# Routing a mixture of experts from residuals that are not yet scaled, and one PSUM bank for each scatter piece

**Trace summary.** One profiled execution on the slowest core, in us unless ns is written; L12 is line 12 of the kernel. 1 busy time (PEld: TensorE's weight loads), 2 busy tenths in 40 slices (PEclk: granted clock), 3 DMA queues, 4 the chain that ended last, 5 costly groups with the idle time before them and its releaser, 6 DMA issues.

```text
span 1830.1 us, 28785 instructions
## 1 busy us (share of the span) xinstructions
PE 1640.8 (90%) x11594; PEld 1524.2 (83%) x11594; DVE 1284.1 (70%) x1471; ACT 946.8 (52%) x980; POOL 735.8 (40%) x239
## 2 busy tenths in 40 slices
PE   3898999799997889999799996899987998898986
PEld 3887989799996879989799995798887877787875
DVE  7599565565556598574565557846985897978977
ACT  5536544444444637455444444454533675665754
POOL 0543436200000544436200000342343698988984
PEclk9999999899998989999899997899997999999998
DMA  6433534555554434535455553353343698988983
GB/s 191 138 116 116 162 116 161 150 184 183 184 183 130 138 93 139 161 117 168 147 183 191 174 190 97 107 155 116 121 156 116 251 350 302 353 302 304 346 299 112
DMA packets 225773, 329.56 MB, mean 180 GB/s; under 512 B 23936, under 2 KB 182528, under 8 KB 225664
## 3 DMA queue, kind: packets, MB, share of 16 engines
q1 hardware_dynamic: 225664, 328.06, 54.5%
HBM read 326.99 MB, written 1.05 MB: 179 GB/s over the span
## 4 chain that ended last, share of the span: by engine, by line
PE 51%; issue 17%; DVE 17%; POOL 13%; ACT 1%; DMA 1%; POOLq 0%; SPq 0%; DVEq 0%; ACTq 0%
PE bank L1981 16%; PE bank L1982 15%; PE bank L1983 15%; POOL w_lo L634 11%; DVE w_lo L1830 6%; DVE w_lo_m L1830 1%; POOL work L650 1%; PE bank L2330 1%; POOL work L658 1%; DMA w_raw<-in_w_in 1%; PE bank L2425 1%; DVE nf L1797 1%; DVE work L1736 1%; DVE work L1213 1%; DVE nf L1636 0%
## 5 line engine op out<-in xcount | busy, mean ns | idle before, releaser
L1981 PE MATMUL bank<-act_h,w_hi 128*128 128x256 f32 (+1 forms) x2176 | 628.9, 289 | 46.1 <-DVE act_l L1218 18.6
L1982 PE MATMUL bank<-act_l,w_hi 128*128 128x256 f32 (+1 forms) x2176 | 618.7, 284 | 0.0
L1983 PE MATMUL bank<-act_h,w_lo 128*128 128x256 f32 (+1 forms) x2176 | 618.0, 284 | 0.0
L634 POOL TENSOR_TENSOR w_lo<-w_raw,w_hi 128x2048 fp32r<-128x2048 f32 x71 | 331.9, 4675 | 420.4 <-ACT w_hi L715 249.1
L1981 PEld LDWEIGHTS bank<-act_h,w_hi 128*128 128x128 f32 x2176 | 417.5, 192 | 57.6 <-DVE act_l L1218 21.5
L1982 PEld LDWEIGHTS bank<-act_l,w_hi 128*128 128x128 f32 x2176 | 418.2, 192 | 0.5
L1983 PEld LDWEIGHTS bank<-act_h,w_lo 128*128 128x128 f32 x2176 | 416.9, 192 | 0.0
L1195 DVE TENSOR_TENSOR w_lo<-w_raw,w_hi 128x2048 fp32r<-128x2048 f32 x106 | 249.5, 2354 | 147.2 <-ACT w_hi L715 146.8
L715 ACT CAST w_hi<-w_raw 128x2048 fp32r<-128x2048 f32 x158 | 300.8, 1904 | 78.6 <-PE bank L1983 69.6
L1981 PE MATMUL bank<-y_h,w_hi 128*128 128x256 f32 x704 | 200.4, 285 | 5.2 <-DVE y_l L1543 2.9
L1982 PE MATMUL bank<-y_l,w_hi 128*128 128x256 f32 x704 | 198.0, 281 | 0.0
(11 more groups left out here) (434 smaller groups left out, 2921.6 us busy)
## 6 DMA issues: line engine op xcount, KB each, us to landing
w_raw<-in_w_in SPq DMA_DIRECT2D x88, 1024.0 KB, 5.5
w_raw<-in_ffn_up SPq DMA_DIRECT2D x48, 1024.0 KB, 5.1
w_raw<-in_e_gate SPq DMA_DIRECT2D x26, 1024.0 KB, 5.0
w_raw<-in_ffn_down SPq DMA_DIRECT2D x24, 1024.0 KB, 4.9
w_raw<-in_e_up SPq DMA_DIRECT2D x23, 1024.0 KB, 5.0
w_raw<-in_e_down SPq DMA_DIRECT2D x23, 1024.0 KB, 5.0
w_raw<-in_w_out SPq DMA_DIRECT2D x16, 1024.0 KB, 5.4
w_raw<-in_w_branch SPq DMA_DIRECT2D x12, 1024.0 KB, 5.0
```

What stands on the lines that cost most here:

```text
L634: nc.gpsimd.tensor_tensor(w_lo[c % RING][:], w_raw[c % RING][:], w_hi[c % RING][:].bitcast(F32), ALU.subtract).then_inc(sem[f"lo_ready{c % ...
L1981: mm(out, a_hi, b_hi, start=first, stop=False, skip_group_check=True)
L1982: mm(out, a_hi, b_lo, start=False, stop=False, skip_group_check=True)
L1983: return mm(out, a_lo, b_hi, start=False, stop=last, skip_group_check=True)
```

**Old kernel.**

| | us |
|---|---|
| median of 3 runs | 1824.28 |
| lowest, highest | 1824.22, 1829.27 |
| the profiled execution | 1831.93, span 1830.1 |
| TensorE (PE) busy in the span | 1640.8 (90%), mean granted clock 0.953 of full |
| VectorE (DVE) busy | 1284.1 (70%) |
| ScalarE (ACT) busy | 946.8 (52%) |
| GpSimd (POOL) busy | 735.8 (40%) |
| DMA, all queues | 329.56 MB, mean 180 GB/s |

**Reference program.**

```python
h = h + jnp.concatenate([y_ssd, y_sc], axis=-1) @ w_out[l]      # 2048 -> 1024
u2 = rmsnorm(h, norm_ffn[l])
h = h + hier_moe(u2, ...)
...
def hier_moe(u, wg_r, bg_r, we_r, be_r, w_gate, w_up, w_down):
    p_group = softmax(t @ wg_r + bg_r)             # 4 groups, the best one is taken
    g_val, g_idx = lax.top_k(p_group, 1)
    e_logits = (t @ we_r + be_r).reshape(-1, 4, 4)
    sel = ...the four experts of the token's group...
    top_v, top_i = lax.top_k(sel, TOP_K)           # the best 2, softmax of the two
    ...
    for e in range(N_EXPERTS):                     # 16 experts, 1024 -> 512 -> 1024
        h = silu(t @ w_gate[e]) * (t @ w_up[e])
        out = out + combine[:, e:e + 1] * (h @ w_down[e])
```

**Patch.** The group and expert weights of the router are multiplied by the norm's gain in advance, on GpSimd. The transposes and the logits of a pair of feature pieces are made from the unscaled residual `hx` after the next chunk of `w_out`, so three of the four pairs are issued between those chunks. The sum of squares is made on TensorE with tokens on the partitions, as two columns beside the logits; ScalarE takes the root of two columns and VectorE its reciprocal. Each token's scale is applied when logits and transposes leave PSUM, and the gain when the gathered tokens leave PSUM (it comes from a second small table, `nff_m`, loaded by four DMAs). The eight scaled pieces `norm_f2`, and the long sum, root and reciprocal over 256 columns, are gone from the routing. Half of `ut_l` is made by VectorE straight from PSUM; the spare group's evictions become eight small ones on each engine, after the eight large ones. The third and fourth expert chunk are split later than before. Of the scatter, pieces 0 to 2 have banks 5 to 7, and piece 3 has bank 2, which the turning of the hidden values also uses; it is issued two chunks later.

```diff
...
 RAWS, SPLITS = 5, 4
+SCATTER = (5, 6, 7, 2)
 CUT = 1344
...
...
-ROUTE_MAX, ROUTE_HOT, ROUTE_SLOTS, ROUTE_OVER, ROUTE_PAIR, ROUTE_COMBINE = 1, 2, 4, 5, 6, 7
-ROUTE_LOGITS, ROUTE_RANK, ROUTE_CSLOT = 1, 2, 3
+ROUTE_SCALE, ROUTE_MAX, ROUTE_HOT, ROUTE_SLOTS, ROUTE_OVER, ROUTE_PAIR, ROUTE_COMBINE = 1, 2, 3, 5, 6, 7, 8
+ROUTE_BIAS, ROUTE_LOGITS, ROUTE_RANK, ROUTE_CSLOT = 1, 2, 3, 4
 TURNED_MOE = 7
...
...
                         sp.dma_start(dst, src).then_inc(sem["par_2"], 16)
+                    for upper, j in ((0, 0), (0, 1), (1, 0), (1, 1)):
+                        sp.dma_start(nff_m[64 * upper:64 * upper + 64, j::2],
+                                     par_2[j::2, Q_NFF + upper:Q_NFF + KT:2],
+                                     allow_slow_non_contiguous=True).then_inc(sem["par_2"], 16)
                 with sp.Fori(0, N_FF - 1) as n:
...
...
-            pool.wait_ge(sem["par_2"], 96)
+            pool.wait_ge(sem["par_2"], 160)
             pool.wait_ge(sem["x_ready"], DEPTH * 8)
             nc.gpsimd.tensor_copy(hx[:, :, 0:META], meta[:]).then_inc(sem["meta_ready"], 1)
+            nc.gpsimd.tensor_tensor(w_route[:], w_route[:], p2[:, Q_NFF:Q_NFF + KT].unsqueeze(2)
+                                    .to_broadcast([P, KT, 20]), ALU.mult).then_inc(sem["moe_consts"], 1)
             for c in range(MIX_2 - 1):
...
...
                            allow_small_or_imprecise_dtypes=True).then_inc(sem["moe_consts"], 1)
-            moe_split(2)
-            moe_split(3)
-            for n, (half, s) in enumerate(((0, 0), (0, 1), (1, 0), (1, 1))):
-                need(pool, "turned", DEPTH, n + 1)
-                cs = slice(half * 512, half * 512 + 512)
-                nc.gpsimd.tensor_tensor(ut_l[:, s, cs], spare_w[:, s * D + half * 512:s * D + half * 512 + 512],
-                                        ut_h[:, s, cs].bitcast(F32), ALU.subtract).then_inc(sem["ut_lo"], 1)
-            for i in range(4, len(MOE)):
+            for s in range(2):
+                need(pool, "turned", DEPTH, 2 * s + 2)
+                nc.gpsimd.tensor_tensor(ut_l[:, s, 0:512], spare_w[:, s * 512:s * 512 + 512],
+                                        ut_h[:, s, 0:512].bitcast(F32), ALU.subtract).then_inc(sem["ut_lo"], 1)
+            for i in range(2, len(MOE)):
                 moe_split(i)
...
...
                     .then_inc(sem["squares"], 1)
-            mixed_out(act)
-            deviation(2, fin_std, T)
-            moe_upper(2)
-            moe_upper(3)
+            act.wait_ge(sem["route_pe"], ROUTE_LOGITS)
+            A(token_std, psum[0][:, 40:42], ACT.Sqrt, bias=eps[:], scale=1.0 / D).then_inc(sem["route_act"], 1)
+            act.wait_ge(sem["route_dve"], ROUTE_SCALE)
             for n, (half, s) in enumerate(((0, 0), (0, 1), (1, 0), (1, 1))):
                 need(act, "turn_done", DEPTH, n + 1)
-                own(nc.scalar.copy(ut_h[:, s, half * 512:half * 512 + 512], psum[n][:]))
-                own.settle()
-                nc.scalar.copy(spare_w[:, s * D + half * 512:s * D + half * 512 + 512], psum[n][:])\
+                A(ut_h[:, s, half * 512:half * 512 + 512], psum[4 + n][:], ACT.Copy, scale=token_r[:, s:s + 1])\
                     .then_inc(sem["turned"], 1)
+                if half == 0:
+                    A(spare_w[:, s * 512:s * 512 + 512], psum[4 + n][:], ACT.Copy, scale=token_r[:, s:s + 1])\
+                        .then_inc(sem["turned"], 1)
+            moe_upper(2)
+            for k in range(KT):
+                act.wait_ge(sem["gathered"], k + 1)
+                A(xt_h[:, k, 0:4 * P], psum[k % 4][:], ACT.Copy, scale=nff_m[:, k:k + 1])\
+                    .then_inc(sem["act_hi"], 1)
+            moe_upper(3)
+            for k in range(KT):
+                A(xt_h[:, k, 4 * P:SLOTS], psum[4 + k // 4][:, (k % 4) * P:(k % 4) * P + P], ACT.Copy,
+                  scale=nff_m[:, k:k + 1]).then_inc(sem["act_hi"], 1)
             act.wait_ge(sem["route_dve"], ROUTE_MAX)
             A(route[0], route[0], ACT.Exp).then_inc(sem["route_act"], 1)
-            for k in range(KT):
-                act.wait_ge(sem["gathered"], k + 1)
-                nc.scalar.copy(xt_h[:, k, 0:4 * P], psum[k % 4][:]).then_inc(sem["act_hi"], 1)
-                if k % 4 == 3:
-                    nc.scalar.copy(xt_h[:, k - 3:k + 1, 4 * P:SLOTS], psum[4 + k // 4][:]
-                                   .rearrange("p (k t) -> p k t", k=4)).then_inc(sem["act_hi"], 1)
             act.wait_ge(sem["route_dve"], ROUTE_PAIR)
...
...
-                dve.wait_ge(sem["route_pe"], ROUTE_LOGITS)
-                step(V.tensor_copy(rt, psum[6][:, 0:40].rearrange("p (s j) -> p s j", s=2)))
+                dve.wait_ge(sem["route_pe"], ROUTE_BIAS)
+                own(V.tensor_copy(route_bias, psum[1][:, 0:20]))
+                dve.wait_ge(sem["route_act"], 1)
+                V.reciprocal(token_r, token_std).then_inc(sem["route_dve"], 1)
+                dve.wait_ge(sem["route_dve"], ROUTE_SCALE)
+                own.settle()
+                for s in range(2):
+                    own(STT(rt[:, s, :], psum[0][:, 20 * s:20 * s + 20], token_r[:, s:s + 1], route_bias,
+                            ALU.mult, ALU.add))
+                own.settle()
                 g = rt[:, :, 0:4]
...
                 first_hit(g, rcol[0], route[1], rcol[1])
-                dve.wait_ge(sem["moe_consts"], 4)
+                dve.wait_ge(sem["moe_consts"], 5)
                 V.tensor_tensor(route[2], route[1], first_of[:].unsqueeze(1).to_broadcast([P, 2, PER_GROUP]),
...
...
                 first_hit(route[3], rcol[3], route[5], rcol[1])
-                dve.wait_ge(sem["route_act"], 1)
+                dve.wait_ge(sem["route_act"], 2)
                 step(V.reduce_sum(rcol[5], route[0], AX_X))
-                dve.wait_ge(sem["route_act"], 2)
+                dve.wait_ge(sem["route_act"], 3)
                 step(V.tensor_scalar(rcol[6], rcol[4], 1.0, None, ALU.add))
...
...
-            def moe_add(q):
-                for i in range(4):
-                    n = 4 * q + i
-                    need(dve, "bank_done", DEPTH, n + 1)
+            def moe_add(q, pieces):
+                for i in pieces:
+                    need(dve, "bank_done", DEPTH, 4 * q + i + 1)
                     V.tensor_tensor(hx[:, 2 * i:2 * i + 2, META:TM], hx[:, 2 * i:2 * i + 2, META:TM],
-                                    psum[5 + n % 3][:].rearrange("p (b t) -> p b t", b=2), ALU.add)\
+                                    psum[SCATTER[i]][:].rearrange("p (b t) -> p b t", b=2), ALU.add)\
                         .then_inc(sem["x2_ready"], 1)
-            dve.wait_ge(sem["par_2"], 96)
+            dve.wait_ge(sem["par_2"], 160)
             scale_2(0, lambda k: x_t[:, k, :], Q_NFIN, norm2_std[:, 0:T], norm2_r[:, 0:T],
...
...
             mixed_out(dve)
-            scale_2(2, lambda k: hx[:, k, META:TM], Q_NFF, fin_std, fin_r, lambda k: norm_f2[:, k, 0:T], T)
+            route_groups()
+            for s in range(2):
+                need(dve, "turned", DEPTH, 5 + s)
+                STT(ut_l[:, s, 512:D], psum[6 + s][:], token_r[:, s:s + 1], ut_h[:, s, 512:D].bitcast(F32),
+                    ALU.mult, ALU.subtract).then_inc(sem["act_lo"], 1)
             moe_split(2)
-            route_groups()
+            for k in range(KT):
+                need(dve, "act_hi", DEPTH, 4 + k + 1)
+                STT(xt_l[:, k, 0:4 * P], psum[k % 4][:], nff_m[:, k:k + 1],
+                    xt_h[:, k, 0:4 * P].bitcast(F32), ALU.mult, ALU.subtract).then_inc(sem["act_lo"], 1)
             moe_split(3)
             for k in range(KT):
-                n = k + k // 4
-                need(dve, "act_hi", DEPTH, 4 + n + 1)
-                V.tensor_tensor(xt_l[:, k, 0:4 * P], psum[k % 4][:], xt_h[:, k, 0:4 * P].bitcast(F32), ALU.subtract)\
-                    .then_inc(sem["act_lo"], 1)
-                if k % 4 == 3:
-                    need(dve, "act_hi", DEPTH, 4 + n + 2)
-                    V.tensor_tensor(xt_l[:, k - 3:k + 1, 4 * P:SLOTS],
-                                    psum[4 + k // 4][:].rearrange("p (k t) -> p k t", k=4),
-                                    xt_h[:, k - 3:k + 1, 4 * P:SLOTS].bitcast(F32), ALU.subtract)\
-                        .then_inc(sem["act_lo"], 1)
+                need(dve, "act_hi", DEPTH, 4 + KT + 4 * (k // 4) + 4)
+                STT(xt_l[:, k, 4 * P:SLOTS], psum[4 + k // 4][:, (k % 4) * P:(k % 4) * P + P],
+                    nff_m[:, k:k + 1], xt_h[:, k, 4 * P:SLOTS].bitcast(F32),
+                    ALU.mult, ALU.subtract).then_inc(sem["act_lo"], 1)
             route_experts()
...
...
                 if (kind, half) == ("U", 0) and e % 4 == 1 and e > 4:
-                    moe_add(e // 4 - 1)
+                    moe_add(e // 4 - 1, (0, 1, 2))
+                if (kind, half) == ("D", 0) and e % 4 == 0 and e > 3:
+                    moe_add(e // 4 - 1, (3,))
```

(122 more changed lines are left out.)

**Forecast.** It took the routing chain after the last w_out chunk and TensorE's four scatter waits as bounds: 4.5 + 16 = 20.5 us off 1824.3 gives 1803.8; expected 1804 us, range 1792 to 1816.

**Outcome.** Faster: a run takes 1.2% less time than it did.

The changed kernel took 1805.87 us in the median (1801.09 to 1808.41, 4 runs) against 1824.25 us (4 runs); the ratio is 0.9881, 95% interval 0.9854 to 0.9908. The profiled execution took 1808.41 us, its span is 1806.6 us.

The account below looks back on a forecast made before the run.

Parts of the forecast that it names:

- TensorE's four waits are the place where time is won: Expert stage: TensorE waits four times, 6.0 us each, 24.0 in all, for VectorE to free a scatter bank; separate banks remove these.
- 16 us for the scatter: Expert stage: the gain counted from removing the four scatter-bank waits, at 4 us each.
- 4.5 for the routing: Routing ahead of the experts: net gain of 4.5 us, after 3 us given back from 7.5.
- a period of four passes can't fall much under 73 us: Expert stage: in a period of about 78.5 us TensorE is busy 72.3 and GpSimd 72.6, which limits the gain.
- 4 of each 6 us were counted: Expert stage: of each 6 us wait at best 5.5 can be won; 4 counted, allowing for new waits.
- the 6 of the forecast: Expert stage: allowance for new waits from late-splitting chunks, the gap between 5.5 us at best and 4 counted per wait.
- the chain from the last chunk to the slots gets 12.5 us shorter: Last w_out chunk to slot matrices: 23.5 us becomes 11, through removing the long norm and most logits and transposes.
- 4 us for the rest: After the last w_out chunk: a quarter of logits and transposes, short sums and a root, besides the group choice.
- the group choice alone having been put at 7: End of the routing chain: from the last logit at 1401.83 to the slots at 1409.05, about 7 us.
- The matmuls that moved between the chunks: Between w_out chunks, where TensorE is the limit: three quarters of logits and transposes cost 7 us at most, 5 estimated.
- the 7.5 of the forecast: Routing up to the slots: 12.5 us saved on the chain less 5 us for moved matmuls, net 7.5.
- later splits and small evictions give some back: After the gather: VectorE and ScalarE get later splits and more small evictions, route_experts waits behind them, 3 us back.

**Why the prediction was right in the time and in part wrong in the steps.**

**The main cause.** The gain comes from the scatter of the experts' sums, not from the routing. In the kernel before, TensorE issued four pieces of a sum in one place over three PSUM banks and stood 6.0 us, four times, for VectorE to add the piece that held the bank: 24.0 us. With the scatter part of the change alone those waits were gone and the kernel took 1800.4 us against 1826.4 (ratio 0.985, 0.982 to 0.988); with the routing part alone the waits stayed at 24.0 us and it took 1828.1 us (ratio 1.0026, 1.0005 to 1.0048). From the first addition of the mixing block's output to the end of the trace the four kernels take 462.1 us (before), 438.2 (changed), 437.8 (scatter alone) and 465.4 (routing alone).

**Right: TensorE's four waits are the place where time is won.** 1804 us was expected and 1805.9 measured, but that closeness is in part luck. The forecast counted 16 us for the scatter and 4.5 for the routing. The traces show 24.3 us after the first turn (TensorE's first transpose of the experts' hidden values, six expert chunks in) and a loss of 0.35 ahead of it, 23.9 in all where 20.5 were forecast: two misses in opposite directions. The medians differ by 18.4 us only; executions reach the last chunks of the mixing block up to 9 us apart, which would account for the rest, but no trace shows it.

**Wrong in size: a period of four passes can't fall much under 73 us, so 4 of each 6 us were counted.** The step took two busy times of a period as fixed, 72.3 us of TensorE and 72.6 of GpSimd. Neither is. TensorE's 72.3 us held matmuls at half the clock: right behind a wait of 6.0 us the granted clock was 0.50 (1.2 GHz) for the first 2 us and 1.00 (2.4 GHz) again within 6 us, while the changed kernel's periods run at 1.00 throughout, and its busy time fell to 71.1 us. GpSimd's 72.6 us held waiting for VectorE: it subtracts on 704 columns in 1.67 us while VectorE doesn't split and in 3.03 us, the median, while it does, and over a period its 24 pieces took 71.8 us before and 66.2 after. Of the four stretches between the groups' sums two fell by 6.1 us, to 72.2, and the others by 4.7 and 7.3. New waits did appear, as forecast, but 4.6 us in all and not the 6 of the forecast: 4.3 us in place of 1.5 for the hidden values' lower part, 3.8 in place of 2.0 for the sum itself. So of the 24.3 us, 19.3 are time that TensorE no longer stands (26.2 us of idle before, 6.9 after) and 5.0 are matmuls that run at the full clock. What sets the new period is open: TensorE is busy 71.1 of 72.2 us, and VectorE all of it, with its waiting for GpSimd counted in.

**Wrong in size: the chain from the last chunk to the slots gets 12.5 us shorter.** It took 24.1 us from the last addition before and 16.3 after, 7.8 less. "4 us for the rest" was 8.2 us: TensorE has 24 single-column sums queued ahead of the last pair (2.66 us), and behind them come 4 transposes, 8 logit matmuls, the bias and 8 more sums. The root, the scale and the group choice took 8.1 us, the group choice alone having been put at 7. The matmuls that moved between the chunks cost 2.5 us and not 5: just two pairs run there, and they run at a granted clock of 1.00, where the logits and transposes of the kernel before, whose times the forecast took, ran at 0.50. Net 5.3 us are won at the slots, against the 7.5 of the forecast.

**Right in direction, wrong in size: later splits and small evictions give some back.** They gave back all of it, not 3 of 7.5 us. VectorE needed 25.0 us from the slots to the last step of the combine weights before and 28.5 us after, since two scaled subtractions for `ut_l` (1.4 us), the third chunk's split (1.55), a wait of 1.04 us for the fourth chunk and eight small evictions in place of two larger ones now lie in between. TensorE reached the slot tables early, stood 3.2 us, and then ran 30 small matmuls in 6.5 us in place of 3.9, at a granted clock of 0.52, the 1.2 GHz level, where the kernel before had 1.00 (2.4 GHz). The Trainium skill, page "TensorE: Matmul & The Clock Gate", section "Part 1: The HAM clock gate", says that the throttled state is the default and that activity releases it; by that rule, the trace agrees: 0.79 us of matmul in 4 us came ahead of the drop. By TensorE's first turn of hidden values the changed kernel is 0.35 us behind the one before.

Moving the combine weights ahead of the gather's evictions took the wait away and put one of 2.5 us into the gather: 437.2 us in place of 438.2. Splitting the fourth chunk early gave 437.9. Neither difference is larger than what equal kernels show. VectorE has more work there (20.4 busy us in place of 16.3 from the slots to the combine weights), but it also stands 6.1 us in the changed kernel for ScalarE's evictions of the gather, so an order that puts small steps of the weights into these gaps may still help. No run tried that, and none took work away from VectorE, so what limits this stretch stays open.

**What of the scatter part does it.** With piece 3 back in the bank of piece 0, in its later place, the waits for additions were 4.2 us in all and the kernel took 1807.5 us (1802.3 to 1808.8), which the changed kernel's runs don't clearly differ from (1801.1 to 1808.4). So issuing the last piece two chunks later is enough to remove 19.8 of the 24 us, and the separate bank on top removes the last 4.2. How much the bank would remove with the piece in its old place is not shown.

**What stays open.** The scatter part wins 24.3 us alone and the routing part loses 3.3 alone, which would make 21.0; together they win 23.9. Of the 2.9 us between, 1.75 lie ahead of the first turn: the kernel with the routing part alone took 78.5 us up to there and the changed one 76.7, with the same instructions, and there the granted clock of the 7.1 us behind the slot tables was 0.75. The other 1.2 us lie later and weren't explained. So how much the routing part costs is known by its runs alone, 0.05 to 0.48%.

**What to carry to other kernels.**

Here a wait of the busiest engine that recurs each period was worth its full length even where two other engines looked full. Ask whether their busy time is work or waiting for each other, by comparing one operation alone and overlapped. Ask too at what granted clock the matmuls behind a wait run, for a busy time read there is too long for the kernel without the wait. Before spending a bank on such a wait, try moving the piece that waits to a place where the other engine has passed; here that was enough for 19.8 of 24 us. A shorter chain ahead of a stage pays only up to the next join: follow every input of the stage's later steps, here the combine weights, before counting it.

**What the runs showed of the hardware that was not expected.**

While both split, VectorE's and GpSimd's subtractions take almost twice as long. VectorE's and GpSimd's part of one chunk in the changed kernel, at 1406 and 1402 us alone and in the expert stage together (in order of time):

```profile
1406.41 1.55 DVE L1840 TENSOR_TENSOR w_lo<-w_raw,w_hi 128x1344 fp32r<-128x1344 f32 x1
...
1715.92 3.07 DVE L1840 TENSOR_TENSOR w_lo<-x_t,w_hi 128x1344 fp32r<-128x1344 f32 x1
```

```profile
1401.96 1.67 POOL L690 TENSOR_TENSOR w_lo<-w_raw,w_hi 128x704 fp32r<-128x704 f32 x1 [1.60 <-ACT w_hi L1082]
```

The medians in the expert stage are 3.06 us for VectorE and 3.03 for GpSimd. The order of the ends shows that this is waiting for turns and not a slower rate. GpSimd's operation here takes about its time alone, and VectorE's, which begins 0.06 us later, ends 1.41 us after it:

```profile
1597.09 1.71 POOL L690 TENSOR_TENSOR w_lo_m<-spare_w,w_hi_m 128x704 fp32r<-128x704 f32 x1
```

```profile
1597.15 3.06 DVE L1840 TENSOR_TENSOR w_lo<-x_t,w_hi 128x1344 fp32r<-128x1344 f32 x1
```

Where both have work without a gap, the ends alternate: GpSimd's at 1717.57 us, VectorE's (the 3.07 us above) at 1718.99, GpSimd's at 1720.54, steps of 1.42 and 1.55 us, near the time of each alone:

```profile
1714.53 3.04 POOL L690 TENSOR_TENSOR w_lo<-x_t,w_hi 128x704 fp32r<-128x704 f32 x1
1717.53 3.01 POOL L690 TENSOR_TENSOR w_lo_m<-spare_w,w_hi_m 128x704 fp32r<-128x704 f32 x1
```

Small operations wait too. A step of VectorE on 128x2 elements, 0.15 to 0.17 us elsewhere, took 1.52 us with an early split of the fourth chunk and ended with GpSimd's subtraction; in the changed kernel two steps of the group choice took 1.15 and 1.19 us while GpSimd made `ut_l`.

So a busy share of 1.00 on both engines at once is no proof that either lacks time: VectorE went from 68.4 to 72.2 busy us in a period and GpSimd from 71.8 to 66.2, with the same instructions. The Trainium skill, page "GPSIMD Engine Reference", section "1. Specifications", says that GpSimd's interfaces to SBUF are shared with VectorE, with contention where a VectorE instruction has two SBUF inputs; both subtractions here have two, and by that rule, the traces agree.
